# The recurrence's ScalarE takes a relu and the first gathering, its gates go in pieces, and one half unit of filling moves

## The chip, the cores and the metric

One core of a Trainium2 chip runs the whole kernel. The metric is the device time of one execution in microseconds (us), lower is better. TensorE does the matmuls, VectorE, ScalarE and GpSimd (the profile's PE, DVE, ACT and POOL) the elementwise work, and SyncE (SP) issues the transfers.

## The reference, cut to what matters

The program is one layer of an encoder on two sequences of 256 and 1024 tokens (1280 rows, 10 tiles of 128): a layer norm, a projection `h = x @ w_in`, neighbourhood attention, a gated recurrence in both directions, a mix of the two branches and an expert layer. The change lies in the recurrence, 4 heads of 128 channels:

```python
f = lb + (1.0 - lb) * jax.nn.sigmoid(z)
log_f = jnp.log(jnp.maximum(f, F_MIN))
k = (1.0 - lb) * jax.nn.sigmoid(-z)
...
b = jnp.cumsum(gc, axis=2)
a = jnp.einsum('bhtk,bhsk,bhtsk->bhts', qc, kc, jnp.exp(diff))
o = o_inter + jnp.einsum('bhts,bhsv->bhtv', a, vc)
S = jnp.exp(b_last)[..., None] * S + jnp.einsum('bhsk,bhsv->bhkv', kc * jnp.exp(b_last[:, :, None] - b), vc)
```

## The kernel before

All engines work in one block, `stage_recurrence`, each with its own program, and wait for one another through semaphores. Each head goes through these steps.

- The keys, weighted by `weights(0)` and `weights(1)` on DVE, are turned by PE into `ring` (`turn_keys`), which ACT copies out (`copy_keys`).
- PE multiplies keys with queries within chunks of 128 tokens, once for the diagonal (`pairs(0)`) and once for each of seven levels of halving (`pairs(1)` to `pairs(7)`), into `hg_l`. For level n, POOL and DVE form differences of running sums, ACT takes their exponential (`exp(hd, n + 1)`), DVE multiplies in queries and keys (`weights(n + 1)`), PE multiplies, and DVE gathers what belongs to the level into `A` under a mask (`gather(n)`, L1373). `gather(0)` (L1368) keeps the diagonal by multiplying with the identity. `A` is a part of the buffer that the profile names `bias_table`.
- `states` on DVE (L1390, L1392) chains the states `S` over the chunks, from PE's products in `ring` (L1143).
- The outputs (L1161, L1163) take `A`, `S` and the values. They wait for `gather(7)`. ACT copies them out (L1256), and a transfer stores them (`o_stored`) before `A` is written again.

The next head is prepared inside the present one: ACT takes its sigmoids and scales (`gates`, after `exp(hd, 3)`), DVE clamps gates for two logarithms (`prepare`, L1308 and L1310: the part above `LN_SPLIT` and the part below), ACT takes the logarithms (after `exp(hd, 5)`), DVE scans them into running sums (`run_sums`, L1334, 20 scans ahead of `gather(7)`), and ACT starts the next head (`start`: five exponentials that wait for all scans).

PE's waits are filled with the projection of later slabs of `w_in`: 36 units here, each of two halves of 12 matmuls 128x128x512 (L1090 to L1092). Units alternate between two PSUM banks (`hg_facc`). `HALVES_AT` says how many halves stand at each level of each head: one ahead of `pairs(n)`, up to two behind it. When both halves of a unit are done, ACT evicts the bank (`evict`, L1184) and counts `f_copied`; the first half of unit i waits until unit i - 2 has been evicted:

```python
if i >= 2:
    pe.wait_ge(f_copied, i - 1)
```

Where ACT evicts is fixed in its program: after each exponential it takes the units that are complete at an earlier point (`units_until`). Heads 0, 1 and 2 begin with half 12, 27 and 42, so a unit's first half is an even number, and heads 0 and 2 stand otherwise to the units than head 1.

Of the kernel before, what the change touches and what calls it, by code (L numbers as in the profile page):

```python
# [31 lines left out]
P = 128  # L32
# [826 lines left out]
HALVES_AT = [(2, 2, 2, 1, 1, 1, 3)] * 3 + [(2, 2, 2, 2, 1, 1, 2)]  # L859


def stage_recurrence(nc, ident, h, hT, xs, ws, lb, lb_in, o, room, carry, filling, o_stored,
# [25 lines left out]
    SETUP, PER = 5 + 3 + MASKS, 3 * 2  # L888
# [3 lines left out]
    with ExitStack() as ctx:  # L892
# [15 lines left out]
        omlb = s.sb("omlb", [P, 2, HG_HEADS])  # L908
# [12 lines left out]
        z_opened = s.sem("z_opened")  # L921
# [59 lines left out]
        with nc.Block() as block:  # L981
# [90 lines left out]
            def _(pe):  # L1072
# [23 lines left out]
                def head(hd, w):  # L1096
# [14 lines left out]
                    def pairs(n):  # L1111

                        for g, (a, count) in enumerate(CHUNK_GROUPS):
                            before = (hd * NL + n - 1) * NG + g + 1
                            if before > 0:
                                pe.wait_ge(a_done, before)
                            for c in range(count):
                                cols = slice((a + c) * P, (a + c + 1) * P)
                                to = l_ps[g][:, c * P:(c + 1) * P]
                                slot = (n + 1) % WS  # L1120
                                if n == 0:
                                    nc.tensor.matmul(to, k[w][:, 0, cols], qT[w][:, cols], start=True, stop=False)
# [31 lines left out]
                    pe.wait_ge(a_done, (hd + 1) * NL * NG)  # L1154
# [18 lines left out]
            def _(act):  # L1173
# [15 lines left out]
                def gates(p, w):  # L1189
# [7 lines left out]
                    for d in range(2 if p else 0):  # L1197
                        one_less, least = (x[:, d, p:p + 1] for x in (omlb, lb))
                        act.wait_ge(z_opened, (p - 1) * 2 + d + 1)
                        nc.scalar.activation(f[:, d], f[:, d], ACT.Identity, bias=least, scale=one_less)  # L1200
                        nc.scalar.activation(k[w][:, d], k[w][:, d], ACT.Copy, scale=one_less).then_inc(z_done, 1)
                    act.wait_ge(q_in[w], 16 * (p // 2) + 16)
                    nc.scalar.activation(qT[w], qT[w], ACT.Silu).then_inc(q_done, 1)

                def logarithms(p):
                    for d in range(2):
                        act.wait_ge(clamped, p * 2 + d + 1)
                        nc.scalar.activation(lf[:, d], lf[:, d], ACT.Ln)
# [22 lines left out]

                def start(hd):
# [36 lines left out]
            def _(dve):  # L1269
# [13 lines left out]
                step.next()  # L1283
                for d in range(2):
# [21 lines left out]
                def clamp(d, count):  # L1306

                    nc.vector.tensor_scalar(lf[:, d], f[:, d], LN_SPLIT, None, ALU.max).then_inc(chain, 1)  # L1308
                    dve.wait_ge(chain, count)
                    nc.vector.tensor_scalar(f[:, d], f[:, d], F_MIN, LN_SPLIT, ALU.max, ALU.min).then_inc(clamped, 1)  # L1310

                def prepare_first():
# [3 lines left out]
                    for d in range(2):  # L1316
# [6 lines left out]
                        clamp(d, count_of.next())  # L1323

                def prepare(p, d):

                    dve.wait_ge(z_done, p * 2 + d + 1)
                    clamp(d, SETUP + PER + (p - 1) * 2 + d + 1)
# [9 lines left out]
                def head(hd, w):  # L1338
# [6 lines left out]
                    def weights(r):  # L1345
# [4 lines left out]
                        else:  # L1350
                            nc.vector.tensor_tensor(y, y, k[w][:, r], ALU.mult).then_inc(w_ready, 1)
# [8 lines left out]
                    def gather(n):  # L1360

                        for g, (a, count) in enumerate(CHUNK_GROUPS):
                            cols, width = slice(a * P, (a + count) * P), count * P
                            dve.wait_ge(l_mm, (hd * NL + n) * NG + g + 1)
                            if n == 0:
                                if hd >= 1:
                                    dve.wait_ge(o_stored, 16 * hd)
                                nc.vector.tensor_tensor(chunked(A[:, cols]), chunked(l_ps[g][:, 0:width]),  # L1368
                                                        ident[:].unsqueeze(1).to_broadcast([P, count, P]), ALU.mult)\
                                  .then_inc(a_done, 1)  # L1370
                            else:
                                dve.wait_ge(a_done, (hd * NL + n - 1) * NG + g + 1)
                                nc.vector.copy_predicated(A[:, cols], mask[:, n - 1, 0:width], l_ps[g][:, 0:width])\  # L1373
                                  .then_inc(a_done, 1)
# [29 lines left out]
                    gather(0)  # L1404
                    for r in range(2, R):
# [7 lines left out]
                        if r in (3, 4) and hd + 1 < HG_HEADS:  # L1413
                            prepare(hd + 1, r - 3)
# [1620 lines left out]
```

## Time and profile before

| what | value |
|---|---|
| median of 3 runs | 2772.08 us (2769.84 to 2774.32) |
| the profiled execution, its own time | 2771.91 us |
| its span | 2770.1 us |
| PE busy | 2673.7 us, 97% of the span |
| DVE / ACT / POOL busy | 1826.8 / 1412.7 / 555.6 us |
| mean granted TensorE clock | 0.985 of full speed |

The span runs from the first to the last instruction. A busy share is one of the whole program, whose stages differ; what a change inside one stage is worth is read from that stage's stretch. The recurrence takes from about 597 us to 949 us, and its four heads from 632 us to 948 us.

### The profile page before, as it was taken

How to read it: one execution, taken by the hardware profiler on the slowest of the kernel's cores; microseconds unless marked ns; L12 is line 12 of the kernel's file. 1: busy time of each engine (PE TensorE's matmuls, PEld its weight loads, DVE VectorE, ACT ScalarE, POOL GpSimd, SP SyncE). 2: the span in 40 equal slices, each digit the busy share in tenths (PEclk: the TensorE clock that was granted, in tenths of full speed). 3: DMA queues.
4: the chain of work that ended last, by engine and by line, in shares of the span. 5: the costliest groups of instructions: out<-in, count | busy, mean ns of one | idle time of the engine just before them, and what ended most of it. 6: DMA issues, size and time to landing. Idle time of an engine off the chain costs nothing.

```text
span 2770.1 us, 44758 instructions
## 1 busy us (share of the span) xinstructions
PE 2673.7 (97%) x18308; PEld 2146.8 (77%) x18308; DVE 1826.8 (66%) x2299; ACT 1412.7 (51%) x1783; POOL 555.6 (20%) x488
## 2 busy tenths in 40 slices
PE   9999999999999999994999999999999999999998
PEld 7888888878888878873777777777777777777776
DVE  7212232778999666566667767767776776677788
ACT  3112222877664434323656656655665666566665
POOL 2000030005554334320001100110101110111334
PEclk9999999999999999996999999999999999999999
DMA  7478875676565563327778878887887788778984
GB/s 247 164 211 242 267 245 146 156 281 225 178 223 199 200 229 119 129 77 265 290 273 302 290 292 289 302 292 273 297 313 284 280 293 315 285 290 318 365 311 150
DMA packets 237452, 686.26 MB, mean 248 GB/s; under 512 B 18729, under 2 KB 65208, under 8 KB 232128
## 3 DMA queue, kind: packets, MB, share of 16 engines
q1 hardware_dynamic: 220480, 630.58, 63.9%
q0 software_dynamic: 16768, 52.82, 7.1%
q8 instruction: 145, 2.38, 0.3%
q14 instruction: 59, 0.48, 0.1%
HBM read 577.46 MB, written 105.88 MB: 247 GB/s over the span
## 4 chain that ended last, share of the span: by engine, by line
PE 51%; DMA 1%; DVE 1%; POOL 0%; issue 0%; ACT 0%; DVEq 0%; POOLq 0%; ACTq 0%
PE moe_strip L2571 12%; PE moe_down L2586 4%; PE moe_up L2586 4%; PE moe_down L2587 4%; PE moe_down L2588 4%; PE moe_up L2587 4%; PE moe_up L2588 4%; PE moe_gate L2586 4%; PE moe_gate L2588 4%; PE moe_gate L2587 4%; PE moe_up L2512 1%; PE moe_turn L2546 1%; DVE pieces_low L2779 0%; PE moe_gate L2521 0%; DMA moe_rows_s<-x,moe_at_in 0%
## 5 line engine op out<-in xcount | busy, mean ns | idle before, releaser
L2779 DVE TENSOR_TENSOR pieces_low<-pieces_raw,moe_high 128x1024 fp32r<-128x1024 f32 x768 | 893.9, 1221 | 353.6 <-PE moe_strip L2571 343.6
L2671 ACT ACTIVATE moe_high<-pieces_raw 128x1024 fp32r<-128x1024 f32 x768 | 769.7, 1052 | 358.7 <-PE moe_up L2588 197.4
L2571 PE MATMUL moe_strip<-pieces_raw,moe_xT_p 128*32 128x256 f32 x4096 | 229.3, 382 | 1.0 <-ACT moe_xT_p L2683 1.0
L2586 PE MATMUL moe_up<-moe_high,moe_xT 128*128 128x512 f32 x512 | 203.0, 396 | 2.0 <-DVE pieces_low L2779 2.0
L2571 PEld LDWEIGHTS moe_strip<-pieces_raw,moe_xT_p 128*32 128x32 f32 x4096 | 130.1, 110 | 96.0 <-issue 12.7
L2586 PE MATMUL moe_gate<-moe_high,moe_xT 128*128 128x512 f32 x512 | 202.2, 395 | 1.7 <-DVE pieces_low L2779 1.7
L2586 PE MATMUL moe_down<-moe_high,moe_hdn 128*128 128x512 f32 x512 | 202.5, 395 | 0.0
L2588 PE MATMUL moe_gate<-pieces_low,moe_xT 128*128 128x512 f32 x512 | 199.7, 390 | 0.0
L2587 PE MATMUL moe_up<-moe_high,moe_xT 128*128 128x512 f32 x512 | 199.6, 390 | 0.0
L2587 PE MATMUL moe_down<-moe_high,moe_hdn 128*128 128x512 f32 x512 | 199.5, 390 | 0.0
L2587 PE MATMUL moe_gate<-moe_high,moe_xT 128*128 128x512 f32 x512 | 199.5, 390 | 0.0
L2588 PE MATMUL moe_down<-pieces_low,moe_hdn 128*128 128x512 f32 x512 | 199.4, 389 | 0.0
L2588 PE MATMUL moe_up<-pieces_low,moe_xT 128*128 128x512 f32 x512 | 199.1, 389 | 0.0
L1059 POOL TENSOR_TENSOR hg_W<-hg_E 128x640 f32<-128x640 f32 (+1 forms) x92 | 163.7, 1807 | 163.3 <-PE hg_l L1126 83.4
L2362 POOL COPY moe_at_in<-main_picks 32x1 uint32<-32x1 uint32 (+1 forms) x32 | 10.4, 354 | 784.5 <-PE moe_up L2512 774.4
L512 DVE COPY fr_out<-fr_acc 128x512 f32<-128x512 f32 (+1 forms) x28 | 17.8, 634 | 186.6 <-PE fr_acc L371 108.4
L2586 PEld LDWEIGHTS moe_up<-moe_high,moe_xT 128*128 128x128 f32 x512 | 96.0, 188 | 34.8 <-issue 13.2
L1090 PE MATMUL hg_facc<-bias_fw,bias_fx 128*128 128x512 f32 x288 | 116.8, 406 | 4.0 <-PEq L103 1.9
L2586 PEld LDWEIGHTS moe_down<-moe_high,moe_hdn 128*128 128x128 f32 x512 | 96.1, 188 | 25.7 <-issue 6.6
L2571 PE MATMUL moe_strip<-pieces_raw,moe_hdn_p 128*32 128x256 f32 x2048 | 113.8, 380 | 0.0
L2586 PEld LDWEIGHTS moe_gate<-moe_high,moe_xT 128*128 128x128 f32 x512 | 96.1, 188 | 21.5 <-issue 1.9
L1092 PE MATMUL hg_facc<-bias_fw,bias_fx 128*128 128x512 f32 x288 | 112.5, 391 | 0.0
(375 smaller groups left out, 5711.3 us busy)
## 6 DMA issues: line engine op xcount, KB each, us to landing
pieces_raw<-in_w_gate_e SPq DMA_DIRECT2D x128, 1024.0 KB, 5.7
pieces_raw<-in_w_up_e SPq DMA_DIRECT2D x128, 1024.0 KB, 7.3
pieces_raw<-in_w_down_e SPq DMA_DIRECT2D x128, 1024.0 KB, 4.9
bias_fx<-xs SPq DMA_DIRECT2D x40, 1024.0 KB, 5.3
fr_raw<-in_w_in SPq DMA_DIRECT2D x16, 1024.0 KB, 8.6
ws<-fr_late_split SPq DMA_DIRECT2D x32, 512.0 KB, 4.7
bias_fw<-ws SPq DMA_DIRECT2D x32, 512.0 KB, 7.7
mo_gates<-h SPq DMA_DIRECT2D x20, 512.0 KB, 4.2
```

The source lines that it names most:

```text
L512: nc.vector.tensor_copy(out[:, n, 0:width(i)], src).then_inc(copied[n], 1)
L1059: last = nc.gpsimd.tensor_tensor(to, a, b, ALU.subtract)
L1090: nc.tensor.matmul(f_acc[i % 2][:], fx[:, i % 2, 0, c, :], hi, start=(c == 0), stop=False)
L1092: last = nc.tensor.matmul(f_acc[i % 2][:], fx[:, i % 2, 1, c, :], hi, start=False, stop=(c == KD - 1))
L2512: last = nc.tensor.transpose(to[:, k * P:(k + 1) * P], rows_s[:, (4 * j + k) * P:(4 * j + k + 1) * P], ident[:])
L2546: last = nc.tensor.transpose(hidden_turned(c)[:, k * P:(k + 1) * P], hid[:, c % 2, k * P:(k + 1) * P], ident[:])
L2571: last = nc.tensor.matmul(strip_ps[j * CP:(j + 1) * CP, kind, :], x, raw[g % RAW][:, k * D + j * STRIP:k * D + (j + 1) * STRIP], start=sta ...
L2586: nc.tensor.matmul(to[:], x_k[:, kk, 0:CS], hi, start=(kk == 0), stop=False)
L2587: nc.tensor.matmul(to[:], x_k[:, kk, CS:2 * CS], hi, start=False, stop=False)
L2588: return nc.tensor.matmul(to[:], x_k[:, kk, 0:CS], lo, start=False, stop=(kk == count - 1))
L2671: nc.scalar.activation(high[:, g % HI, cols], raw[g % RAW][:, cols], ACT.Copy).then_inc(hi_done, 1)
L2779: nc.vector.tensor_tensor(low[g % RAW][:, cols], raw[g % RAW][:, cols], high[:, g % HI, cols].bitcast(F32), ALU.subtract).then_inc(lo_done, 1)
```

## The change

For heads 1 to 3, `gates` is split. The sigmoids and the silu stay after `exp(hd, 3)`; the scaling of one direction each stands after `exp(hd, 4)` and `exp(hd, 5)` (`scale_gates`), and holds a new relu that replaces DVE's first clamp (L1308). The logarithms move one exponential on, and DVE's remaining clamps one level on. The logarithm of the upper part gets `LN_SPLIT` as a bias. The first gathering moves from DVE to ACT (`open_pairs`): the masks of the seven levels cover all but the diagonal, so it is a plain copy. `start(hd + 1)` now stands ahead of the head's last evictions. In `HALVES_AT` one half of level three moves to level seven in heads 0 to 2. Semaphores `a_opened` and `k_scaled` carry the new orders; two small operations are added to DVE's setup.

```diff
-HALVES_AT = [(2, 2, 2, 1, 1, 1, 3)] * 3 + [(2, 2, 2, 2, 1, 1, 2)]
+HALVES_AT = [(2, 2, 1, 1, 1, 1, 4)] * 3 + [(2, 2, 2, 2, 1, 1, 2)]
...
-                            before = (hd * NL + n - 1) * NG + g + 1
-                            if before > 0:
-                                pe.wait_ge(a_done, before)
+                            if n == 1:
+                                pe.wait_ge(a_opened, hd * NG + g + 1)
+                            elif hd + n > 0:
+                                pe.wait_ge(a_done, (hd * LEVELS + max(n - 1, 0) - 1) * NG + g + 1)
...
-                        for _ in range(2):
+                        for _ in range(3):
                             fill((hd, "pairs", n))
...
-                    for d in range(2 if p else 0):
-                        one_less, least = (x[:, d, p:p + 1] for x in (omlb, lb))
-                        act.wait_ge(z_opened, (p - 1) * 2 + d + 1)
-                        nc.scalar.activation(f[:, d], f[:, d], ACT.Identity, bias=least, scale=one_less)
-                        nc.scalar.activation(k[w][:, d], k[w][:, d], ACT.Copy, scale=one_less).then_inc(z_done, 1)
...
+                def scale_gates(p, w, d):
+                    one_less, least, over = (x[:, d, p:p + 1] for x in (omlb, lb, lb_over))
+                    act.wait_ge(z_opened, (p - 1) * 2 + d + 1)
+                    nc.scalar.activation(lf[:, d], f[:, d], ACT.Relu, bias=over, scale=one_less)
+                    nc.scalar.activation(f[:, d], f[:, d], ACT.Identity, bias=least, scale=one_less).then_inc(z_done, 1)
+                    nc.scalar.activation(k[w][:, d], k[w][:, d], ACT.Copy, scale=one_less).then_inc(k_scaled, 1)
...
+                def open_pairs(hd):
+
+                    if hd >= 1:
+                        act.wait_ge(o_stored, 16 * hd)
+                    for g, (a, count) in enumerate(CHUNK_GROUPS):
+                        act.wait_ge(l_mm, hd * NL * NG + g + 1)
+                        nc.scalar.activation(A[:, a * P:(a + count) * P], l_ps[g][:, 0:count * P], ACT.Copy)\
+                          .then_inc(a_opened, 1)
...
-                        if r == 5 and hd + 1 < HG_HEADS:
+                        if r in (4, 5) and hd + 1 < HG_HEADS:
+                            scale_gates(hd + 1, 1 - w, r - 4)
+                        if r == 6 and hd + 1 < HG_HEADS:
                             logarithms(hd + 1)
                         if r == 2:
+                            open_pairs(hd)
                             copy_keys(hd, 1)
                             evict(units_until((hd, "keys")))
                         else:
                             evict(units_until((hd, "pairs", r - 2)) - (r == R - 1))
-                    evict(units_until((hd, "pairs", NL - 1)))
                     if hd + 1 < HG_HEADS:
                         start(hd + 1)
+                    evict(units_until((hd, "pairs", NL - 1)))
...
-                def clamp(d, count):
+                def clamp(d):
 
-                    nc.vector.tensor_scalar(lf[:, d], f[:, d], LN_SPLIT, None, ALU.max).then_inc(chain, 1)
-                    dve.wait_ge(chain, count)
                     nc.vector.tensor_scalar(f[:, d], f[:, d], F_MIN, LN_SPLIT, ALU.max, ALU.min).then_inc(clamped, 1)
...
-                    gather(0)
...
-                        if r in (3, 4) and hd + 1 < HG_HEADS:
-                            prepare(hd + 1, r - 3)
+                        if r in (4, 5) and hd + 1 < HG_HEADS:
+                            prepare(hd + 1, r - 4)
```

The end of head 1 on ACT before, from the exponentials of levels five and six on: evictions of `hg_facc`, the start of head 2 (from `hg_decay` on), and the copies of head 1's outputs from `hg_ring`.

```order
L1230 ACTIVATE hg_W<-hg_W 128x2560 x2
L1184 ACTIVATE bias_table<-hg_facc 128x512
L1230 ACTIVATE hg_W<-hg_W 128x2560
L1184 ACTIVATE hg_fout<-hg_facc 128x512
L1184 ACTIVATE bias_table<-hg_facc 128x512
L1234 ACTIVATE hg_decay<-hg_E 128x20
L1223 ACTIVATE hg_W<-hg_E 128x1280
L1224 ACTIVATE hg_W<-hg_W 128x1280
L1226 ACTIVATE hg_W<-hg_E 128x1280
L1227 ACTIVATE hg_W<-hg_W 128x1280
L1256 ACTIVATE bias_table<-hg_ring 128x512 x2
L1256 ACTIVATE bias_table<-hg_ring 128x256
```

All three evictions that the head's last level needs stand ahead of the start, one of them ahead of the last exponential. The same place after the change, from the exponentials of levels six and seven on (L1236 is the exponential, L1188 the eviction, L1249 to L1233 the start, L1274 the copy of the outputs):

```order
L1236 ACTIVATE hg_W<-hg_W 128x2560 x2
L1249 ACTIVATE hg_decay<-hg_E 128x20
L1229 ACTIVATE hg_W<-hg_E 128x1280
L1230 ACTIVATE hg_W<-hg_W 128x1280
L1232 ACTIVATE hg_W<-hg_E 128x1280
L1233 ACTIVATE hg_W<-hg_W 128x1280
L1188 ACTIVATE bias_table<-hg_facc 128x512
L1188 ACTIVATE hg_fout<-hg_facc 128x512
L1188 ACTIVATE bias_table<-hg_facc 128x512
L1274 ACTIVATE bias_table<-hg_ring 128x512 x2
L1274 ACTIVATE bias_table<-hg_ring 128x256
L1221 ACTIVATE bias_table<-hg_ring 128x512 x2
```

The start of head 2 has moved ahead of all three evictions, units 18, 19 and 20, whose halves are 36 to 41. In heads 0 and 2 two evictions stand behind it, those of units 11 and 12 and of units 26 and 27.

DVE in head 1 before, from the weights of level two's exponential (`weights(3)`) to the gathering of level two:

```order
L1349 TENSOR_TENSOR hg_W<-hg_W,hg_qT 128x1280
L1356 TENSOR_TENSOR hg_W<-hg_W,hg_k 128x20x32 x2
L1373 COPY_PREDICATED bias_table<-hg_mask,hg_l 128x512 x2
L1373 COPY_PREDICATED bias_table<-hg_mask,hg_l 128x256
L1308 TENSOR_SCALAR hg_lf<-hg_f 128x1280
L1310 TENSOR_SCALAR hg_f<-hg_f 128x1280
L1343 TENSOR_TENSOR hg_W<-hg_E 128x80x8
L1349 TENSOR_TENSOR hg_W<-hg_W,hg_qT 128x1280
L1356 TENSOR_TENSOR hg_W<-hg_W,hg_k 128x40x16 x2
L1373 COPY_PREDICATED bias_table<-hg_mask,hg_l 128x512 x2
L1373 COPY_PREDICATED bias_table<-hg_mask,hg_l 128x256
L1308 TENSOR_SCALAR hg_lf<-hg_f 128x1280
```

The same stretch after the change, up to the clamp that is left (L1372 and L1381 are the weights, L1394 the gathering, L1366 the difference, L1330 the clamp):

```order
L1372 TENSOR_TENSOR hg_W<-hg_W,hg_qT 128x1280
L1381 TENSOR_TENSOR hg_W<-hg_W,hg_k 128x20x32 x2
L1394 COPY_PREDICATED bias_table<-hg_mask,hg_l 128x512 x2
L1394 COPY_PREDICATED bias_table<-hg_mask,hg_l 128x256
L1366 TENSOR_TENSOR hg_W<-hg_E 128x80x8
L1372 TENSOR_TENSOR hg_W<-hg_W,hg_qT 128x1280
L1381 TENSOR_TENSOR hg_W<-hg_W,hg_k 128x40x16 x2
L1394 COPY_PREDICATED bias_table<-hg_mask,hg_l 128x512 x2
L1394 COPY_PREDICATED bias_table<-hg_mask,hg_l 128x256
L1330 TENSOR_SCALAR hg_f<-hg_f 128x1280
```

The two clamps have gone from between the first level's gathering and the next difference; one clamp of this direction now follows the second level's gathering.

## Rows read from the trace of the kernel before

**Rows 1.** Windows of the four heads, from outputs to outputs: busy time by engine.

```profile
631.98:706.02 74.04, 69.05 (x421) 60.41 (x421) 70.92 (x95) 47.83 (x43) 34.43 (x21) 1.00 0.57 202
706.02:787.58 81.56, 74.98 (x472) 66.03 (x472) 76.42 (x96) 52.22 (x48) 43.43 (x24) 1.00 0.59 203
787.58:865.90 78.32, 74.64 (x472) 66.35 (x472) 74.13 (x96) 51.64 (x47) 40.56 (x24) 1.00 0.54 179
865.90:942.23 76.33, 74.34 (x473) 66.46 (x474) 60.05 (x72) 27.40 (x26) 36.74 (x22) 1.00 0.58 200
```

**Rows 2.** Waits in the recurrence, 626 to 950 us: total, times, longest.

```profile
PE hg_ring L1161 <- DVE bias_table L1373: 6.9, 3, 2.3
...
PE hg_l L1126 <- DVE bias_table L1373: 4.8, 4, 2.0
...
PE hg_ring L1143 <- DVE hg_S L1392: 3.7, 4, 1.6
...
DVE hg_S L1392 <- PE hg_ring L1143: 7.8, 4, 2.0
```

**Rows 3.** PE's timeline at the end of head 0: start, duration.

```profile
690.80 2.47 PE L1126 MATMUL hg_l<-hg_W 128*128 128x128 f32 x20 [0.29 <-DVE bias_table L1373]
...
693.02 0.48 PE L1090 MATMUL hg_facc<-bias_fw,bias_fx 128*128 128x512 f32 x1
...
695.84 2.39 PE L1126 MATMUL hg_l<-hg_W 128*128 128x128 f32 x20
...
703.32 0.39 PE L1092 MATMUL hg_facc<-bias_fw,bias_fx 128*128 128x512 f32 x1
...
706.02 0.49 PE L1161 MATMUL hg_ring<-wroom,bias_table 128*128 128x128 f32 x2 [2.31 <-DVE bias_table L1373]
```

**Rows 4.** DVE's timeline through head 1.

```profile
717.01 1.62 DVE L1368 TENSOR_TENSOR bias_table<-hg_l,main_ident 128x512 f32<-128x512 f32 x3 [0.56 <-DMA o<-bias_table]
...
731.15 1.88 DVE L1392 SCALAR_TENSOR_TENSOR hg_S<-hg_S,hg_decay,hg_ring 128x128 f32<-128x128 f32 x5 [1.95 <-PE hg_ring L1143]
...
735.54 1.55 DVE L1356 TENSOR_TENSOR hg_W<-hg_W,hg_k 128x640 f32<-128x640 f32 x2
...
738.59 1.76 DVE L1308 TENSOR_SCALAR hg_lf<-hg_f 128x1280 f32<-128x1280 f32 x1
...
743.99 1.49 DVE L1349 TENSOR_TENSOR hg_W<-hg_W,hg_qT 128x1280 f32<-128x1280 f32 x1 [0.98 <-ACT hg_W L1230]
...
745.40 3.75 DVE L1356 TENSOR_TENSOR hg_W<-hg_W,hg_k 128x640 f32<-128x640 f32 x2
...
750.65 0.82 DVE L1308 TENSOR_SCALAR hg_lf<-hg_f 128x1280 f32<-128x1280 f32 x1
...
777.47 8.50 DVE L1334 TENSOR_TENSOR_SCAN hg_E<-hg_lf,hg_f 128x128 f32<-128x128 f32 x20
...
785.89 1.64 DVE L1373 COPY_PREDICATED bias_table<-hg_mask,hg_l 128x512 f32<-128x512 uint8 x3
```

**Rows 5.** POOL's timeline in head 1, the differences of level five.

```profile
744.76 5.60 POOL L1059 TENSOR_TENSOR hg_W<-hg_E 128x640 f32<-128x640 f32 x3 [3.18 <-PE hg_l L1126]
```

**Rows 6.** ACT's timeline in head 1 and at its end.

```profile
730.34 1.45 ACT L1200 ACTIVATE hg_f<-hg_f,bias_lb,hg_omlb 128x1280 f32<-128x1280 f32 x1
...
739.70 0.60 ACT L1184 ACTIVATE hg_fout<-hg_facc 128x512 f32<-128x512 f32 x1 [0.99 <-PE hg_facc L1092]
...
741.61 2.35 ACT L1230 ACTIVATE hg_W<-hg_W 128x2560 f32<-128x2560 f32 x1
...
786.00 0.24 ACT L1234 ACTIVATE hg_decay<-hg_E 128x20 f32<-128x20 f32 x1
...
790.79 0.58 ACT L1256 ACTIVATE bias_table<-hg_ring 128x512 f32<-128x512 f32 x1
```

**Rows 7.** PE's first matmul in the stage behind the recurrence.

```profile
950.93 0.77 PE L1734 MATMUL mo_acc_out<-bias_fw,bias_fx 128*128 128x512 f32 x1 [2.74 <-PEq L103]
```

**Rows 8.** The window that follows it, with PE's granted clock (PEclk).

```profile
951.00:954.00 3.00, 3.00 (x7) 2.38 (x8) 2.15 (x2) 3.00 (x4) 0.42 (x1) 0.51 0.91 232
```

More of the change, by code:

```diff
@@ L887, in stage_recurrence @@
     MASKS = 1 + 2 * LEVELS
-    SETUP, PER = 5 + 3 + MASKS, 3 * 2
+    SETUP, PER = 5 + 2 + 3 + MASKS, 3 * 2
     U = len(LATER) * NT
@@ L907, in stage_recurrence @@
         below = W[:, 0, 1, 512:1024]
-        omlb = s.sb("omlb", [P, 2, HG_HEADS])
+        omlb, lb_over = s.sb("omlb", [P, 2, HG_HEADS]), s.sb("lb_over", [P, 2, HG_HEADS])
+        split = s.sb("split", [P, 1])
         lb_e, lb_r = s.sb("lb_e", [P, 2, HG_HEADS]), s.sb("lb_r", [P, 2, HG_HEADS])
@@ L920, in stage_recurrence @@
              "a_done", "ds_mm", "s_made", "o_mm", "o_copied", "chain", "lb_ready"))
-        z_opened = s.sem("z_opened")
+        z_opened, a_opened, k_scaled = s.sem("z_opened"), s.sem("a_opened"), s.sem("k_scaled")
         ki_groups = [(0, a, n) for a, n in CHUNK_GROUPS] + [(1, a, n) for a, n in reversed(CHUNK_GROUPS)]
@@ L1121, in pairs @@
                                 if n == 0:
+                                    if hd >= 1:
+                                        pe.wait_ge(k_scaled, 2 * hd)
                                     nc.tensor.matmul(to, k[w][:, 0, cols], qT[w][:, cols], start=True, stop=False)
@@ L1151, in head @@
                         pairs(n)
-                        for _ in range(2):
+                        for _ in range(3):
                             fill((hd, "pairs", n))
-                    pe.wait_ge(a_done, (hd + 1) * NL * NG)
+                    pe.wait_ge(a_done, (hd + 1) * LEVELS * NG)
                     pe.wait_ge(s_made, (hd + 1) * NS)
@@ L1207, in logarithms @@
                         act.wait_ge(clamped, p * 2 + d + 1)
-                        nc.scalar.activation(lf[:, d], lf[:, d], ACT.Ln)
+                        nc.scalar.activation(lf[:, d], lf[:, d], ACT.Ln, bias=split[:])
                         nc.scalar.activation(f[:, d], f[:, d], ACT.Ln, scale=1.0 / LN_SPLIT).then_inc(ln_done, 1)
@@ L1230, in exp @@
                         nc.scalar.activation(W[:, r % WS], W[:, r % WS], ACT.Exp).then_inc(exp_done, 1)
+                def open_pairs(hd):
+                    if hd >= 1:
+                        act.wait_ge(o_stored, 16 * hd)
[3 more added lines that the diff above has]
+                          .then_inc(a_opened, 1)
                 def start(hd):
@@ L1283, in _ @@
                 step.next()
+                nc.vector.tensor_scalar(lb_over[:], lb[:], LN_SPLIT, None, ALU.subtract).then_inc(chain, 1)
+                step.next()
+                nc.vector.memset(split[:], LN_SPLIT).then_inc(chain, 1)
+                step.next()
                 for d in range(2):
@@ L1322, in prepare_first @@
                         dve.wait_ge(chain, count_of.next())
-                        clamp(d, count_of.next())
+                        nc.vector.tensor_scalar(lf[:, d], f[:, d], LN_SPLIT, LN_SPLIT, ALU.max, ALU.subtract)\
+                          .then_inc(chain, 1)
+                        dve.wait_ge(chain, count_of.next())
+                        clamp(d)
                 def prepare(p, d):
                     dve.wait_ge(z_done, p * 2 + d + 1)
-                    clamp(d, SETUP + PER + (p - 1) * 2 + d + 1)
+                    clamp(d)
                 def run_sums(p):
@@ L1350, in weights @@
                         else:
+                            if hd >= 1:
+                                dve.wait_ge(k_scaled, (hd - 1) * 2 + r + 1)
                             nc.vector.tensor_tensor(y, y, k[w][:, r], ALU.mult).then_inc(w_ready, 1)
@@ L1364, in gather @@
                             dve.wait_ge(l_mm, (hd * NL + n) * NG + g + 1)
[L1365 to L1370, printed above, removed]
-                            else:
-                                dve.wait_ge(a_done, (hd * NL + n - 1) * NG + g + 1)
-                                nc.vector.copy_predicated(A[:, cols], mask[:, n - 1, 0:width], l_ps[g][:, 0:width])\
-                                  .then_inc(a_done, 1)
+                            if n == 1:
+                                dve.wait_ge(a_opened, hd * NG + g + 1)
+                            else:
+                                dve.wait_ge(a_done, (hd * LEVELS + n - 2) * NG + g + 1)
+                            nc.vector.copy_predicated(A[:, cols], mask[:, n - 1, 0:width], l_ps[g][:, 0:width])\
+                              .then_inc(a_done, 1)
                     def states():
```

## The prediction

> **What bounds the kernel now.** I read the table of windows first. Over the four heads PE is busy 293.0 of 310.3 us, sum of [rows 1]: 69.05, 74.98, 74.64 and 74.34 us, at full granted clock. So PE sets the time and all that can be won here is what it idles, some 17 us. The waits say where: 6.9 us ahead of the outputs of heads 0 to 2 (L1161), 4.8 us ahead of levels (L1126), 3.7 us on the states (L1143) [rows 2]. PE's timeline shows the first kind: its last filling matmul in head 0 starts at 703.32 and the outputs at 706.02, after 2.31 us of waiting for DVE's last gathering [rows 3]. On DVE that gathering stands behind 8.50 us of scans, and it starts at 785.89 in head 1, at once behind them [rows 4]. DVE is busy 76.42 of 81.56 us of head 1 [rows 1], so work taken off it brings the scans' end forward. I call that end S, and reckon each head from S to its outputs.
>
> **The wait that is added.** PE's sequence at the end of heads 0 to 2 becomes: one half, `pairs(7)`, three halves, outputs. The first half of unit i needs unit i - 2 evicted. Head 0 ends with halves 23, then 24, 25, 26; half 26 opens unit 13 and needs unit 11 (halves 22 and 23). Up to now unit 11 was evicted ahead of `start(1)`. Now the last eviction ahead of the start is that of unit 10, and unit 11 comes behind it. The start waits for all scans. So PE's last half waits for: scans, start, one eviction. Head 2 (halves 53 to 56, unit 26) is the same. Head 1 ends with 38, then 39, 40, 41: half 40 needs unit 18, which is behind the start too, and two halves stand behind that wait.
>
> The cost: the start takes from 786.00 to 790.79, 4.79 us, and begins 0.11 behind S at 785.89 [rows 4, 6]. An eviction takes 0.60 (739.70) [rows 6]. A half may therefore start at S + 5.5. A half is 12 matmuls: 695.84 - 693.02 = 2.8 us [rows 3]. Outputs start at S + 8.3 in heads 0 and 2 and, with two halves, at S + 11.1 in head 1. Now it is S + 1.7 (the window of head 1 ends with the outputs' start at 787.58 [rows 1], S is 785.89), which I take for all three. For an unchanged S this is +6.6, +9.4 and +6.6: **+22.6 us**.
>
> What hides it? Nothing: PE has no other work between. It arrives 10.6 us behind the end of `pairs(6)` (a half 2.8, `pairs(7)` 693.02 - 690.80 = 2.2, two halves 5.6 [rows 3]; 7.8 in head 1), and may go on 14.4 behind it at the earliest: 0.4 for the last piece of gathering, 8.5 of scans, 5.5. So it idles at least 4.0 us (6.6 in head 1), and by as much more as DVE is late with `gather(6)`. Behind it are the outputs, the next head's turned keys, ACT's copies of the outputs, DVE's `qi` of the next head (its buffer is free when the outputs are done), and SP's stores. SP's queue has the store of unit 11 or 18 ahead of one tile load; that load is needed only behind a half or two, the outputs and the next head's first products, so I cost it at nothing; were it late, PE would wait for it in the next head, by less than the start's 5 us.
>
> **The clock.** After 2.74 us without work PE's next matmul takes 0.77 us [rows 7] in place of 0.48 [rows 3], and the window behind it has a granted clock of 0.51, that is, mostly the level of 1.2 GHz [rows 8]. Seven matmuls started in these 3 us, where the half's pace of 2.8 / 12 = 0.235 would start 13: 6 x 0.235 = 1.4 us are lost. The new idle stretch is longer than that one. I take 1.4 to 2.0 us for each of three: **+5 us** in all.
>
> **What comes off DVE.** Per head, `gather(0)` (1.62 us, and 0.56 of wait for the store, which moves to ACT) and two clamps L1308 (1.76 and 0.82 in head 1) [rows 4]: 4.8 us; in the other heads, where both clamps are slow ones, near 5. It does not all arrive at S. First, DVE then reaches the states sooner and waits longer for PE's products behind a half, a wait of 1.95 us already now [rows 4]; nearly all of the 2.2 us saved ahead of it go there. Second, in head 1 the exponential of level three starts at 741.61, behind the eviction that waits for PE's half and started at 739.70 [rows 6]; DVE's weights wait 0.98 for it [rows 4]. Neither is moved by DVE, so the clamp that is gone from ahead of it (1.76 us, with its partner) turns into waiting, and the two clamps that are left stand behind it, as the second pair did before (0.82 each). S comes 0.5 earlier against the head's start. Third, in heads 0 and 2 the next gathering must wait for `pairs(2)`, which PE reaches after the same four halves as before; about 3 us of lead are left, and 1 us goes back when POOL's burst of 5.60 us [rows 5] falls on weights (3.75 us where 1.55 is usual [rows 4]) and no longer on a clamp. I take S earlier by 3.0, 0.5 and 1.6: **-5.1 us**. Bounds: nothing at all or 3 us later in sum; all of the DVE time, -15.3.
>
> A rule on this: the Trainium skill, GPSIMD Engine Reference, Specifications, says that GpSimd's interface is shared with VectorE, with contention for instructions in a two-port mode or with two SBUF inputs. By the slow rows the two clamps of a head are worth up to 3.4 us; by that rule the burst only moves to multiplications, and they are worth twice their 0.82, 1.6, so three heads would save 5 us less than the bound of 15.3. It speaks against the change. The pair 3.75 and 1.55 agrees.
>
> **The rest.** Half a unit leaves level three: PE comes to levels four to six 2.8 us sooner and waits there instead (in the 4.8 us of [rows 2]); in heads 0 to 2 these waits no longer reach the end, as PE has 4 us and more to wait there. If that cover is gone they cost up to the moved half, 2.8 us a head. ACT gains two relus (near the 1.45 of L1200 [rows 6]) and three copies (at most 0.60 each, as the eviction) per head; it is busy 52 of 82 us in head 1 [rows 1], and the copies stand where PE is about to fill a half. Nothing. Head 3 has no start and unchanged halves; its wait for the states (part of the 3.7) goes: **-1.5 us**.
>
> The sum: 22.6 + 5 - 5.1 - 1.5 = **+21.0**, on 2771.9 of the profiled execution, its span of 2770.1 and 1.8 around it, which is 0.2 below the median of the runs: 2793 us.
>
> **Rivals.**
> - *DVE's relief arrives whole.* For: DVE is busy nearly all of heads 0 to 2. Against: the two waits above. 22.6 + 5 - 15.3 - 1.5 = +10.8, 2783.
> - *ACT or POOL make S late.* The logarithms come one exponential later, ahead of level six's exponential, and POOL's bursts hit more multiplications. 22.6 + 6 + 3 - 1.5 = +30, 2802.
> - *No change that can be told.* DVE waits for PE alone. In head 0 `pairs(6)` ends at 690.80 + 2.47 = 693.27, 12.75 ahead of the outputs [rows 3]. New: 14.4 + 2.8 = 17.2 (20.0 in head 1), less 2.8 for the half that no longer stands ahead: over three heads 1.65 + 4.45 + 1.65 = +7.8, less at most the 8.5 of idle in [rows 2], plus the clock's 4.2, less 1.5: +2, 2774.
> - *Faster: the eviction is not waited for.* It decides where the bank's eviction is done when PE arrives, 10.6 behind the end of `pairs(6)` (7.8 in head 1). Then the 6.9 and perhaps 5 of the other idle go, -12, 2760. But S + 5.5 is at least 14.4 behind that end. It would take an eviction that I have placed wrongly.
>
> **Chances.** Forecast 0.72, relief whole 0.12, late S 0.09, no change 0.04, faster 0.03. The forecast's own range is 2785 to 2799; with the other cases to both sides, 2781 to 2801 holds 8 in 10. A measurement of this kernel tells about 0.2%, 5.5 us, from no change: faster 0.03, same 0.05, slower 0.92.
>
> **What would show it.** Right: PE idle 4 to 11 us once in each of heads 0 to 2, ahead of a matmul of `hg_facc` and released by ACT's eviction, with PEclk below 1 behind it; no wait of L1161's successor for DVE; ACT's evictions right behind the five exponentials; head 1 longest. Wrong: these fillings run through; or S more than 3 us earlier against the head's start in head 1 or 2, which breaks the term on DVE; or no drop of the clock.

## The result and the profile after

| | before | after |
|---|---|---|
| median of the runs | 2771.86 us (4 runs, 2769.84 to 2774.32) | 2794.83 us (4 runs, 2793.15 to 2796.06) |
| ratio, 95% interval | | 1.0077 [1.0064, 1.009] |
| profiled execution / its span | 2771.91 / 2770.1 | 2793.92 / 2792.1 |
| mean granted TensorE clock | 0.985 | 0.979 |

The changed kernel is 23.0 us slower; 2793 was forecast. First the page of after: PE is now busy 2685.4 us, against 2673.7 before. That is not more work but more time for the same 18308 matmuls, and DVE is busy 12 us less, which didn't help.

```profile
PE 2685.4 (96%) x18308; PEld 2156.0 (77%) x18308; DVE 1814.5 (65%) x2283; ACT 1425.2 (51%) x1801; POOL 561.6 (20%) x488
```

The windows from outputs to outputs (the first from head 0's turned keys, as there) answer to [rows 1] (window; length, PE, PEld, DVE, ACT, POOL busy; PEclk, DMA share, GB/s):

```profile
632.21:711.93 79.72, 71.80 (x421) 63.21 (x420) 75.37 (x93) 54.36 (x50) 42.96 (x24) 0.96 0.51 182
711.93:805.98 94.05, 80.65 (x473) 69.57 (x472) 70.72 (x91) 55.26 (x51) 42.81 (x23) 0.91 0.46 160
805.98:892.39 86.41, 79.15 (x473) 70.39 (x472) 73.09 (x91) 55.99 (x52) 42.37 (x23) 0.92 0.51 182
892.39:966.91 74.52, 73.96 (x474) 66.29 (x472) 52.07 (x66) 25.36 (x26) 30.39 (x18) 1.00 0.61 206
```

Heads 0 to 2 are longer by 5.7, 12.5 and 8.1 us, head 3 is shorter by 1.8. Their sum is +24.5, so the whole loss is here. The granted clock, 1.00 in all four before, is 0.96, 0.91 and 0.92 in the three that lose. PE's waits of after, 626 to 980 us (total, times, longest), answer to [rows 2]:

```profile
PE hg_l L1130 <- DVE bias_table L1394: 9.1, 3, 3.1
PE hg_facc L1091 <- issue: 8.9, 1, 8.9
PE hg_facc L1091 <- ACT hg_fout L1188: 4.8, 1, 4.8
PE hg_facc L1091 <- ACT bias_table L1188: 4.1, 1, 4.1
...
PE hg_facc L1091 <- DMA bias_fw<-ws: 1.7, 5, 0.5
```

The 6.9 us ahead of the outputs and the 3.7 on the states are gone. In their place stand three waits of a filling matmul, 17.8 us, and more waiting at the levels, 9.1 for 4.8. ACT's timeline at the end of head 0 shows what the first of the three is:

```profile
702.01 0.24 ACT L1249 ACTIVATE hg_decay<-hg_E 128x20 f32<-128x20 f32 x1 [14.87 <-DVE hg_E L1357]
702.16 1.25 ACT L1229 ACTIVATE hg_W<-hg_E 128x1280 f32<-128x1280 f32 x1
...
705.64 1.25 ACT L1233 ACTIVATE hg_W<-hg_W 128x1280 f32<-128x1280 f32 x1
706.80 0.57 ACT L1188 ACTIVATE hg_fout<-hg_facc 128x512 f32<-128x512 f32 x1
707.28 0.58 ACT L1188 ACTIVATE bias_table<-hg_facc 128x512 f32<-128x512 f32 x1
```

ACT stood free for 14.87 us ahead of the start. The eviction for which PE waits needs unit 11's second half, whose last matmul starts at 694.65, so for the last 7 us of that time it could have run; it stands behind the five exponentials and begins at 706.80. PE in head 0 resumes at once:

```profile
707.52 0.48 PE L1091 MATMUL hg_facc<-bias_fw,bias_fx 128*128 128x512 f32 x1 [4.78 <-ACT hg_fout L1188]
...
708.64 0.63 PE L1091 MATMUL hg_facc<-bias_fw,bias_fx 128*128 128x512 f32 x1
...
711.93 0.38 PE L1165 MATMUL hg_ring<-wroom,bias_table 128*128 128x128 f32 x2
```

The half behind the wait takes 4.41 us for a usual 2.8: its first matmul takes 0.48 us, as usual, and from the third on they take 0.63 where 0.39 is usual, at a granted clock of 0.61 over the half (between the levels of 1.2 and 2.4 GHz, as a part of the half ran at either). In head 1 two halves stand behind the wait, and the timeline shows something else besides:

```profile
795.36 0.77 PE L1091 MATMUL hg_facc<-bias_fw,bias_fx 128*128 128x512 f32 x1 [8.86 <-issue]
...
799.87 0.55 PE L1091 MATMUL hg_facc<-bias_fw,bias_fx 128*128 128x512 f32 x1 [0.34 <-DMA bias_fw<-ws]
801.35 0.50 PE L1091 MATMUL hg_facc<-bias_fw,bias_fx 128*128 128x512 f32 x1 [0.47 <-DMA bias_fw<-ws]
```

Here the first matmul behind the wait already takes 0.77 us. From 799.87 on PE waits for each block of weights, five times. SP's queue waits in the same stretch (780 to 806 us):

```profile
SPq L1016 <- ACT bias_table L1188: 18.6, 1, 18.6
```

The queue stands for 18.6 us at the store of the late eviction's result. Behind that store are the loads of five of the eight weight blocks of the next slab. Half 40, the first of the two, opens that slab: its first three blocks had been loaded earlier, its fourth and the four of half 41 had not.

With S the scans' end, as in the prediction (us):

| | head 0 | head 1 | head 2 |
|---|---|---|---|
| S to outputs before | 1.70 | 1.69 | 1.69 |
| S to outputs after | 10.03 | 16.18 | 10.70 |
| S to PE's first half behind the wait | 5.62 | 5.56 | 5.61 |
| head's turned keys to S: before | 72.34 | 73.96 | 70.72 |
| the same after | 69.69 | 72.06 | 69.91 |

### The profile page after: what moved, and what is told of

Read it like the earlier page. It is cut to its first block, busy times and chain, and to the rows that moved or that the text cites. A ratio compares the mean times of both kernels' runs of the same rounds, so it can differ in the third digit from the quotient of the medians.

```text
span 2792.1 us, 44766 instructions
## 1 busy us (share of the span) xinstructions
PE 2685.4 (96%) x18308; PEld 2156.0 (77%) x18308; DVE 1814.5 (65%) x2283; ACT 1425.2 (51%) x1801; POOL 561.6 (20%) x488
## 4 chain that ended last, share of the span: by engine, by line
PE 49%; DVE 1%; DMA 1%; issue 1%; POOL 1%; ACT 0%; POOLq 0%; DVEq 0%; ACTq 0%
PE moe_strip L2591 12%; PE moe_up L2606 4%; PE moe_up L2607 4%; PE moe_up L2608 4%; PE moe_gate L2606 4%; PE moe_gate L2608 4%; PE moe_gate L2607 4%; PE moe_down L2606 4%; PE moe_down L2607 4%; PE moe_down L2608 4%; DMA out<-moe_norm_x 1%; DVE pieces_low L2799 1%; PE moe_turn L2566 0%; PE moe_up L2532 0%; DMA moe_rows_s<-x,moe_at_in 0%
## 5 line engine op out<-in xcount | busy, mean ns | idle before, releaser
L2382 POOL COPY moe_at_in<-main_picks 32x1 uint32<-32x1 uint32 (+1 forms) x32 | 21.7, 707 | 784.6 <-PE moe_up L2532 774.5
L1091 PE MATMUL hg_facc<-bias_fw,bias_fx 128*128 128x512 f32 x288 | 121.1, 421 | 23.5 <-issue 8.9
L512 DVE COPY fr_out<-fr_acc 128x512 f32<-128x512 f32 (+1 forms) x28 | 17.8, 634 | 185.9 <-PE fr_acc L371 108.0
L1093 PE MATMUL hg_facc<-bias_fw,bias_fx 128*128 128x512 f32 x288 | 115.1, 400 | 0.0
L1092 PE MATMUL hg_facc<-bias_fw,bias_fx 128*128 128x512 f32 x288 | 115.1, 400 | 0.0
```

The source lines that it names most:

```text
L512: nc.vector.tensor_copy(out[:, n, 0:width(i)], src).then_inc(copied[n], 1)
L1091: nc.tensor.matmul(f_acc[i % 2][:], fx[:, i % 2, 0, c, :], hi, start=(c == 0), stop=False)
L1092: nc.tensor.matmul(f_acc[i % 2][:], fx[:, i % 2, 0, c, :], lo, start=False, stop=False)
L1093: last = nc.tensor.matmul(f_acc[i % 2][:], fx[:, i % 2, 1, c, :], hi, start=False, stop=(c == KD - 1))
L2382: nc.gpsimd.tensor_copy(to[n][:], picks[n][:, e:e + 1]).then_inc(at_ready, 1)
```

## The experiments

Each ratio is to the kernel before, timed on the same chip. "Turned keys" are the matmuls with which a head begins.

**The last eviction alone behind the start.** The changed kernel with the units that are complete evicted ahead of `start`:

```diff
                     if hd + 1 < HG_HEADS:
+                        evict(units_until((hd, "pairs", NL - 1)) - 1)
                         start(hd + 1)
                     evict(units_until((hd, "pairs", NL - 1)))
```

> The changed kernel with all evictions but the last of heads 0 to 2 put back ahead of the start; the last stays behind it. If the wait of the filling half for an eviction behind the start carries the loss, PE's idle stretches of 4.8, 8.9 and 4.1 us ahead of hg_facc go, and with them the slow matmuls behind them and the late weight blocks of head 1; outputs then start within 4 us of the scans' end in every head. What stays is PE's wait of some 3 us ahead of a level in each head, with its own slow matmuls: about 2767 us, slightly faster than before. If the moved work itself (relu and first gathering on ScalarE, bursts of GpSimd falling on multiplications) or the moved half carries the loss, it stays at 2790 or more.

Measured 2769.93 us, 0.9986 [0.9977, 0.9995]: 25 us less than after, by one line. No filling matmul waits for ACT. The outputs stand at S + 3.16, 3.25 and 4.06. That is more than the 1.7 of before: no matmul of the outputs waits for DVE any more, they follow PE's own third half. So the waits of PE ahead of the levels are no longer hidden by a wait at the end, and they are long:

```profile
PE hg_l L1130 <- DVE bias_table L1395: 12.6, 4, 5.6
```

**The start ahead of the evictions, alone.** The kernel before, with `start` moved as in the change and nothing else.

> The kernel before with one edit: the start of the next head ahead of the last evictions. The wait theory: with the old placing of halves, head 1's third half finds its unit evicted, heads 0 and 2 do not; there the outputs come 8.3 us behind the scans' end in place of 1.7, plus about 2 us of slow matmuls in each: 2 x 8.6 = +17, 2789 us, and a wait ahead of hg_facc twice, not three times. The rival, that the loss comes from the work moved to ScalarE or from the half: 2772 us.

Measured 2789.1 us, 1.0055 [1.004, 1.007]. Outputs stand at S + 10.28, 1.69 and 10.66, with a wait of PE of 8.9 us in each of heads 0 and 2. Head 1 is spared: with the old halves the eviction of unit 18, which half 40 needs, stands ahead of the last exponential. It is the moved half that brings head 1 in.

**The moved half taken back.** The changed kernel with the old `HALVES_AT`.

> The changed kernel with the old HALVES_AT. The wait theory: the wait goes in head 1 alone, where the outputs then start about 2 to 3 us behind the scans' end in place of 16.2, and stays in heads 0 and 2; 12 to 15 us less than the changed kernel, 2780 to 2783 us. If the half at level three were the cause by itself: back to 2772 or less. If it plays no part: 2795.

Measured 2782.66 us, 1.0032 [1.0021, 1.0043]: 12 us less than after. Outputs stand at S + 10.34, 1.69 and 10.87; the level waits are 3.4 us. The late eviction costs heads 0 and 2 the same with the half or without.

**The weight blocks ahead of the store.** The changed kernel with SP's next five loads of weight blocks issued before the store that waits for the late eviction, and no longer at their old place.

```diff
-                    if new_slab:
+                    if new_slab and i != 2 * NT - 1:
...
+                    if i == 2 * NT - 2:
+                        for n in range(KRING + KD, KRING + KD + 5):
+                            load_block(n)
```

> The changed kernel with SyncE's loads of the first five weight blocks of the third slab put ahead of the store of unit 18, which waits for the late eviction. In the changed kernel PE's two last halves of head 1 take 10.6 us, of which about 3 us are waits for these blocks. If the blocks are late because their loads stand behind that store, the waits go and head 1's outputs start 13.2 us behind the scans' end in place of 16.2: 2792 us, 3 less than the changed kernel. If the blocks are late for the memory's sake, nothing changes.

Measured 2793.23 us, 1.0069 [1.0054, 1.0085]. Head 1's outputs come at S + 13.07 in place of 16.18, and no matmul there waits for a block. So 3.1 us of head 1 are SP's queue. The two halves behind the wait take 7.5 us here for a usual 5.6, so 1.9 us of head 1 are the clock. The whole time falls by 1.6 only. From the outputs of head 3 to the end the profiled executions of all kernels here range from 1824.7 to 1829.5 us without any change in that part, so a few microseconds of a head can't be read from the total and are read from the head.

**PE kept at work in the wait.** The changed kernel with 12, 30 and 12 small matmuls, whose results are overwritten, ahead of the half that waits.

> The changed kernel with 12, 30 and 12 small matmuls of 128 columns, about 0.22 us each, put into PE's wait in heads 0, 1 and 2, ahead of the half that waits for the late eviction. They write a PSUM bank that the outputs overwrite. They fill 2.7, 6.7 and 2.7 us of the waits of 4.8, 8.9 and 4.1 us, so less than 2.3 us without work is left, a gap after which the kernel before shows no slow matmuls. If the slow matmuls behind the wait come from PE's idling, they go: a half takes 2.8 us again in place of 4.4 and 5.1, the outputs of heads 0 and 2 start 8.4 us behind the scans' end, and the kernel takes 4 to 6 us less, 2789 to 2791 us. If the half is slow for another reason (its operands, the transfers that run then), 2795 us.

Measured 2794.49 us, 1.0078 [1.0064, 1.0091]: for the total the expectation missed. In head 0 it holds. PE idles 1.43 us in place of 4.78, and the half takes 2.83 us in place of 4.41:

```profile
707.52 0.47 PE L1091 MATMUL hg_facc<-bias_fw,bias_fx 128*128 128x512 f32 x1 [1.43 <-ACT hg_fout L1193]
...
710.35 0.38 PE L1170 MATMUL hg_ring<-wroom,bias_table 128*128 128x128 f32 x2
```

In head 1 the first matmul behind the wait is fast again (0.47 us for 0.77), but the weight blocks set the pace, so a full clock gains little there (S + 16.10 for 16.18). In head 2 the small matmuls end 2.10 us too early and the fall comes all the same, within the half (0.40 us, then 0.60 and 0.63):

```profile
885.45 0.47 PE L1091 MATMUL hg_facc<-bias_fw,bias_fx 128*128 128x512 f32 x1 [2.10 <-ACT bias_table L1193]
886.22 0.40 PE L1091 MATMUL hg_facc<-bias_fw,bias_fx 128*128 128x512 f32 x1
886.44 0.60 PE L1092 MATMUL hg_facc<-bias_fw,bias_fx 128*128 128x512 f32 x1
...
887.26 0.63 PE L1091 MATMUL hg_facc<-bias_fw,bias_fx 128*128 128x512 f32 x1
```

Head 3's outputs start 3.4 us earlier than after; in the total that drowns.

**The old order of evictions.** The changed kernel with `start` behind all evictions, as before.

> The changed kernel with all of the last evictions ahead of the start, as in the kernel before. Heads 0 and 2 end as with the last eviction alone behind it. In head 1 the start now waits for the very last filling half, some 3 us behind the scans' end; the turned keys of head 2 stand 6 us further, so most of that is covered: 2770 to 2773 us. If the start's place mattered by itself (the purpose of moving it), it would be above 2775.

Measured 2769.02 us, 0.9988 [0.9979, 0.9998]. Whether the last eviction of a head stands ahead of the start or behind makes no difference that can be told (0.9988 against 0.9986); the evictions before it are what matters.

**Both taken back.** The order of the first experiment and the old halves. What is left of the change is what moves between DVE and ACT.

> The changed kernel with the last eviction alone behind the start and the old HALVES_AT, so that only the work moved between VectorE and ScalarE is left of the change. The run with the last eviction alone behind the start still waits 12.6 us ahead of levels, with slow matmuls behind each wait of 3 us and more; with the half back at level three these waits should shrink to the 3.4 us that the run with the old HALVES_AT shows. About 10 us less than that run, 2760 us, and clearly faster than before. If the moved half gave more cover at the end than it takes at the levels, it would be above 2770.

Measured 2764.03 us, 0.9972 [0.9962, 0.9982], for some 2760 expected. It is 0.28% faster than the kernel before and beats the changed one. The turned keys of a head stand 69.12, 72.85 and 69.13 us ahead of S, which is 3.2, 1.1 and 1.6 us less than before; outputs come at S + 1.7, and head 3, from its turned keys to its outputs, is 2.2 us shorter. That is 8.1 us; 1.6 of them are lost again in head 2, where the clock falls in the outputs (windows at the next experiment). From head 0's turned keys to head 3's outputs it takes 303.8 us, before 310.3: 6.5 of the 8 us by which the medians differ are won there. The moved half, then, costs 4 to 5 us even where the order of evictions is harmless (ratios of 0.9986 and 0.9988 against 0.9972).

**The exponential ahead of the eviction in head 1.** In that fastest version DVE waits 3.65 us in head 1 for an exponential that stands behind an eviction that waits for PE. This kernel puts the eviction behind it:

```diff
-                            evict(units_until((hd, "pairs", r - 2)) - (r == R - 1))
+                            evict(units_until((hd, "pairs", r - 2)) - (r == R - 1) - (hd == 1 and r == 3))
```

> The kernel after the change with both moves of filling taken back (the last eviction alone behind the start, the old halves), and with one edit more: in head 1 the second eviction that stands ahead of level three's successor goes behind the next exponential. Theory: what bounds head 1 there is a coupling. The eviction waits for PE's half, the exponential stands behind the eviction, DVE waits 3.65 us for the exponential, and PE waits 2.8 us for the level and then runs pairs at the slow clock. With the edit DVE's wait of 3.65 us in head 1 becomes under 1 us, the scans of head 1 end 2 to 4 us earlier against the head's start, and the time is 2758 to 2762 where 2764.0 was measured without the edit. Rival: head 1 is bound by what follows (the differences of POOL, or the bank's second half, which now waits for a later eviction), then DVE's wait only moves on and the time is 2763 to 2766.

Measured 2767.52 us, 0.9979 [0.9971, 0.9988]. The theory missed and the rival is nearer. The interval overlaps that of the fastest version (0.9972 [0.9962, 0.9982]), so the times alone show neither a gain nor a loss. The turned keys stand 72.72 us ahead of S, for 72.85. DVE's wait only moved: it waits 1.70 us for the next exponential, behind an eviction that waits 5.04 for PE's half, and 3.94 for level six's, which stands behind the logarithms. From head 0's turned keys to head 3's outputs this kernel takes 2.0 us more than the fastest version, and 1.6 of them are the clock in head 0, which the windows of the outputs show. First the fastest version, then this one, from just behind the outputs' start in head 0 to the turned keys of head 1:

```profile
705.11:710.91 5.80, 5.80 (x52) 5.80 (x53) 4.89 (x3) 4.75 (x6) 5.80 (x4) 1.00 0.13 48
```

```profile
705.33:712.76 7.43, 7.43 (x53) 7.43 (x54) 6.53 (x3) 4.75 (x6) 6.84 (x4) 0.77 0.10 37
```

The same matmuls without a wait take 5.80 us at a granted clock of 1.00 and 7.43 at 0.77. Ahead of both PE idles the same, 2.31 and 2.28 us. In head 2 both kernels lose in this way, so it is no difference between them. From the outputs' start to the turned keys of head 3, the fastest version and then this one:

```profile
862.18:869.71 7.53, 7.53 (x52) 7.53 (x53) 6.53 (x3) 4.85 (x6) 6.95 (x4) 0.77 0.09 36
```

```profile
863.94:871.30 7.36, 7.36 (x52) 7.36 (x53) 6.35 (x3) 4.96 (x6) 6.95 (x4) 0.79 0.10 37
```

The kernel before takes 5.91 us for these outputs, at a granted clock of 1.00.

**The first gathering alone.** The kernel before with that one part of the change.

> The kernel before with one part of the change alone: the first gathering is ScalarE's plain copy in place of VectorE's multiplication. Theory of the prediction: 2.2 us a head come off DVE ahead of the states, and nearly all of it turns into a longer wait of DVE for PE's products in the heads that stand behind a half. Then DVE's wait for these products grows by 1 to 2 us a head, PE's wait for the states (3.7 us before) shrinks, and the time is 2769 to 2772 where 2772 to 2774 was measured before. Rival: the relief arrives whole in each head, then the scans end 2 us earlier in each and the time is 2764 to 2767.

Measured 2776.31 us, 1.0011 [1.0002, 1.002], above the 2769 to 2772 expected. S comes 0.3, 0.8 and 0.2 us earlier against the turned keys, of 2.2 us taken off DVE in each head. A part of the rest is waiting for PE's products (four heads; 7.8 us before [rows 2]):

```profile
DVE hg_S L1399 <- PE hg_ring L1144: 11.9, 5, 3.0
```

With head 3, 1.6 us shorter, 3.0 us were won between the turned keys and the outputs. In heads 1 and 2 this wait takes it: the last run of the states starts 0.5 us earlier against the turned keys. In head 0 it starts 1.95 earlier, and that is lost behind it: DVE waits 0.58 us for an exponential, and a difference that took 0.81 us takes 1.97, under a burst of POOL's. The profiled execution shows none of the 3.0 us in its total: head 0 began 1.7 us later, and the clock fell in the outputs of head 1, which take 7.53 us for 5.91. It is itself 3.7 us below the median of this kernel's runs, which spread from 2768.6 to 2783.1; what the others lose isn't shown.

**The moved half once more, with the exponential first.** The eviction of the eighth experiment and the change's `HALVES_AT`.

> The kernel with the exponential of level three ahead of the second eviction in head 1, and with the change's move of one half from level three to level seven, the last eviction alone behind the start. Theory: the half fills a wait ahead of the outputs that is about 2 us, and takes its cover from the levels, where PE then waits about 3 us in each of heads 0 and 2 and meets the slow clock behind it. So it is 2 to 6 us slower than the kernel with the exponential first and the old halves: 2763 to 2767. Rival: the half's place at level seven pays once head 1 is no longer held by the eviction, then it is faster than that kernel by 1 to 3 us.

Measured 2770.02 us, 0.9991 [0.9982, 0.9999], 2.5 above the same kernel with the old halves: within the 2 to 6 us expected, though the two intervals overlap a little. PE waits 11.1 us at levels, 4.8 at the longest. The moved half pays in none of the kernels here.

## Why the prediction came out as it did

**The added wait: right.** The term named the eviction of unit i - 2 behind the start, at S + 5.5; measured S + 5.62, 5.56, 5.61. One line takes the whole loss away, and the start's move put alone into the kernel before brings it in for heads 0 and 2. The 22.6 us of this term are the core of the loss. PE idled 4.78, 8.86 and 4.11 us there; the prediction's least for heads 0 and 2, given as 4.0, is 3.8 by its own terms (14.4 - 10.6).

**SP's queue: wrong.** The step that failed is "SP's queue has the store of unit 11 or 18 ahead of one tile load ..., so I cost it at nothing". Behind the store of unit 18 stood more than a tile. Unit 20 is the first of a slab, and five of its eight weight blocks are loaded one iteration later, so PE met them at once, in head 1, where two halves follow the wait. It costs 3.1 us in head 1 by the experiment on the weight blocks. The prediction looked one load deep into the queue and for the next head; the due time was that of the very next unit.

**The clock: right in kind, a little small.** Forecast were 1.4 to 2.0 us for each of three, +5. From S to the outputs the three heads became longer by 8.33, 14.49 and 9.01, 31.8 in sum, where wait and clock together were put at 27.6. Of the 4.2 missing, 3.1 are the weight blocks, 0.8 the clock and 0.3 the wait. Head 0's half lost 1.6 us, head 2's 2.3 (5.09 for 2.8), and head 1's two 1.9, by the experiment on the weight blocks: 5.8 in all. The experiment with small matmuls shows for heads 0 and 1 that it is the idle stretch that causes it. The row from which the price was taken was no sure guide: in the trace of after the same 2.74 us of waiting stand ahead of the next stage, and there the clock stays at full speed. It did fall behind all three new waits.

**DVE's relief: right in sum, split otherwise.** -5.1 was forecast as 3.0, 0.5 and 1.6; measured 2.65, 1.90 and 0.81, in sum 5.36. Without the late eviction and the moved half the same moves give 3.2, 1.1 and 1.6. Its first reason, that nearly all of the 2.2 us ahead of the states goes into waiting for PE's products, holds for heads 1 and 2: in after the last run of the states starts only 0.5 us earlier there. In head 0 it starts 1.7 us earlier, so the reason fails there. The first gathering alone brings 1.4 of 6.6 us in three heads, but not by this wait alone, as said with that run. (Its bound of 15.3 is 14.8 by its own terms, 4.8 and twice near 5.) The second reason, the exponential behind the eviction, stands in the trace of after as a wait of DVE of 3.63 us at 749.29; the eighth experiment adds that it isn't a bound by itself, since two more such waits stand behind it.

**POOL's burst: right in kind.** It was reckoned for heads 0 and 2, so head 0 is the place to look. DVE before, from the clamps behind the first level's gathering on, then the same place after, then POOL after:

```profile
660.06 1.76 DVE L1308 TENSOR_SCALAR hg_lf<-hg_f 128x1280 f32<-128x1280 f32 x1
661.86 1.88 DVE L1310 TENSOR_SCALAR hg_f<-hg_f 128x1280 f32<-128x1280 f32 x1
663.66 0.81 DVE L1343 TENSOR_TENSOR hg_W<-hg_E 128x640 f32<-128x640 f32 x1
664.39 1.48 DVE L1349 TENSOR_TENSOR hg_W<-hg_W,wroom 128x1280 f32<-128x1280 f32 x1
```

```profile
658.60 1.76 DVE L1366 TENSOR_TENSOR hg_W<-hg_E 128x640 f32<-128x640 f32 x1
660.28 2.66 DVE L1372 TENSOR_TENSOR hg_W<-hg_W,wroom 128x1280 f32<-128x1280 f32 x1
```

```profile
657.05 4.54 POOL L1060 TENSOR_TENSOR hg_W<-hg_E 128x640 f32<-128x640 f32 x3 [8.97 <-PE hg_l L1130]
```

Before, the burst (from 658.54, 4.51 us long) falls on the two clamps, 1.76 and 1.88 us where 0.82 and 0.83 are usual: 2.0 us. After, it falls on the difference and the first multiplication, 1.76 for 0.81 and 2.66 for 1.48: 2.1 us. So the burst moved from the clamps onto weights and difference, as reckoned, and it gives back all that it had cost the clamps, not 1 us. In head 1 the next burst falls on the same multiplications in both kernels, 3.75 us [rows 4] and 3.77 for 1.55. The Trainium skill, GPSIMD Engine Reference, Specifications, puts contention on instructions in a two-port mode and on those with two SBUF inputs, and by that rule clamps and multiplications should both be hit; the trace agrees. The gathering takes 1.70 us under the burst (at 657.01 in head 0 after) and 1.64 [rows 4] without one.

**The level waits: right while the cover stood.** They grew to 9.1 us in after and cost little, since PE waited again ahead of the end. Not foreseen: the clock falls behind them too, as in head 0, where 20 matmuls take 3.92 us and not 2.39. With the eviction mended the cover is gone, and the moved half costs 4 to 5 us, less than the forecast's upper limit of 2.8 a head.

**Head 3:** -1.5 forecast, -1.7 measured from turned keys to outputs.

**The total:** +24.5 us from head 0's turned keys to head 3's outputs against +21.0 forecast; head 3's outputs stand 24.7 later in the span, and the whole span is longer by +22.0. Of the 2.7 between, 1.4 are in the next stage: its first matmul takes 0.47 us, no longer 0.77 [rows 7]. The rest lies within the spread of the later stages. So the forecast, 2 us off in the total, owes part of its nearness to that: what it missed in the recurrence, 3.1 us of SP's queue, was partly given back behind it.

## What to carry to other kernels

When an operation that waits long is moved in a queue, list what falls in behind it, and for each the one who waits for its result, through to the transfers: here an eviction freed a bank for PE, and its store held back the next weights. Free time on an engine (14.87 us of ACT) is no help where the order of its program puts the long wait first. Work that fills a wait of 2 us at the end is no gain if it leaves waits of 3 to 5 us open elsewhere.

## What the hardware showed

In the recurrence the granted clock fell behind idle stretches of PE as short as 2.0 us, but not behind every one of 2 to 3 us. One of the shortest is a wait of 2.01 us ahead of a level in the ninth kernel, behind which 20 matmuls take 4.02 us for 2.39; in the kernel before a wait of 1.99 us stands ahead of a level, and 20 matmuls take 2.47 behind it. Waits of 2.28 to 2.31 us ahead of the outputs stand in five traces, eleven of them. Six cost nothing: the three of before, one of the fastest version's two and two of the ninth kernel's three. Behind the other five (in the second, the seventh, twice in the eighth and in the ninth) the outputs took 7.4 to 7.5 us for 5.9. The longer waits are no surer guide. Two waits ahead of a level, both in head 0, first in after, then in the kernel of the fourth experiment:

```profile
683.20 3.92 PE L1130 MATMUL hg_l<-hg_W 128*128 128x128 f32 x20 [3.14 <-DVE bias_table L1394]
```

```profile
683.39 2.47 PE L1133 MATMUL hg_l<-hg_W 128*128 128x128 f32 x20 [3.15 <-DVE bias_table L1397]
```

A wait of 2.74 to 2.77 us stands ahead of the next stage in all twelve traces; behind it the granted clock stays at 1.00 in four (after and the fourth, sixth and seventh kernels) and falls in eight, the kernel before among them [rows 8]. Behind each of the waits of 3.9 to 8.9 us in the recurrence slow matmuls followed. Where the clock falls, the first matmul behind the wait is slow at once (0.77 us behind 8.86 and 4.11 us in after), or the slow ones begin later: 0.3 us after PE resumes (707.83 behind 707.52), 1.0 us (886.44 behind 885.45) or 1.5 us (706.73 behind 705.22 in the eighth kernel). What decides whether a wait of 2 to 3 us costs was not settled. So an edit that shifts the program by a microsecond can move a head by 1.6 us through the clock alone, and 1.6 of the 2.0 us that the eighth kernel lost in the recurrence against the fastest are of that kind.
